# Output gates between the steps of the first two chains of an RWKV and HGRN layer

## The chip, the core and the metric

One core of a Trainium2 chip runs the whole program in one launch. Its engines each have an instruction queue of their own and work through it in order: TensorE (PE: matrix products into PSUM), VectorE (DVE), ScalarE (ACT: activations and PSUM copies), GpSimd (POOL), and SyncE (SP), which issues the large loads. They meet at semaphores. The metric is the device time of one execution in microseconds; everything is fp32.

## The reference, cut to what matters

Two blocks run one after the other on 256 tokens of width 1024. The change touches only the first, which mixes three branches and gates them:

```python
p_lat = (_layer_norm(h_x) * (1.0 + sc_l) + sh_l) @ w_in        # latent tokens
p_ctx = (_layer_norm(h_ctx) * (1.0 + sc_c) + sh_c) @ w_in      # context tokens
pv_l, u_l, fh_l, g_l = _split_proj(p_lat)                      # g_l: 1024 columns, latent only
y_rl   = _rwkv_branch(shift3(u_c), shift3(u_l), ...)           # D_RWKV = 384, two directions
o_hl   = _hgrn_branch(fh_c, fh_l, ...)                         # D_HGRN = 384, two directions
pool_l = _pool_branch(pv_l, ...)                               # D_POOL = 256
mix_l  = concatenate([pool_l, y_rl, o_hl]) * silu(g_l)
new_x  = _layer_norm(ALPHA * h_x + gt_l * (mix_l @ w_out)) * ln_g + ln_b
```

The second block (two transformer layers with three kinds of attention) takes `new_x`; its code is the same in both kernels but for line numbers.

## The kernel before, in words

Feature columns lie on the 128 partitions in tiles, tokens along the free axis, context in columns 0 to 255 and latent in 256 to 511. `D_RWKV` and `D_HGRN` are three tiles each, so both recurrences run for `j` = 0, 1, 2 (`JT`). Weights come in chunks of 2 MB through a ring of three slots (`FIRST` lists them with their slots); SP waits for `chunks_used` and loads in list order.

The recurrences are cut into *streams* of short steps, named by a letter in `GROUPS`. For each `j`: E prepares RWKV (gates, scans, decays, keys), S computes scores, L the full triangles, I inverts a triangular matrix by doubling in six levels of two steps (products `i` and `x`, each needing a copy of the one before), C walks the chain of four chunks in two steps each (`rhs`, then `u` and `s`), Y reads out, H is HGRN (token transposes, "diag", levels 0 to 6, "cross", output), Q and N normalise the HGRN and RWKV outputs, M is the output product of the last round. T is the tail of the projection: HGRN columns ("fh" and two chunks as seven products instead of eight), pool ("pv", "pool", "pmix"), the gain, and four gate products g0 to g3.

`order_of_streams` writes one string of letters. All engines walk this string in the same order (`run_streams`), each doing its own part of a step, so a letter's place fixes the place of the work in all queues at once. PSUM banks are dealt out in that order by pools: "tail" and "rwkv" share four banks, "prepare" has two, "hgrn" two; a product waits until its bank has been emptied.

Names that come up later: `xt` the modulated tokens, `mix` the gates and then the gated branches (1024 columns in eight tiles), `xh`, `xth`, `nd`, `n6` the four quarters of ring slot 0 in which the inverse works, `xf` the inverse in full, `rh` and `ru` ScalarE's copies of `rhs` and `u`, which the next product needs, `sw`, `cl`, `km`, `la` the decays and keys in slot 1, `h_gates` and `h_ready` the semaphores of HGRN's inputs, `zeroed` that of cleared corners. In the profile, L1579 is a gate product, L1147 an HGRN level, L1035/L1039 the chain's `rhs`, L1050 its `u`, L1058/L1060/L1062 its `s`, L951/L960 the inverse, L1460 any transpose, L2009 any ScalarE copy, L1875/L1877/L1882 ScalarE's decays. An fp32 product is two passes on PE; the profile counts passes.

## Time and profile before

| | us |
|---|---|
| time, median of 3 runs | 1534.54 (1533.4 to 1536.74) |
| time of the profiled execution | 1532.59 |
| its span, first to last instruction | 1530.7 |
| PE busy | 1437.3 (94%) |
| VectorE busy | 817.2 (53%) |
| ScalarE busy | 343.4 (22%) |
| GpSimd busy | 279.2 (18%) |
| mean granted TensorE clock | 0.977 |

The first block ends at about 545 us of the span, the rest is the second block. Idle time in brackets in a timeline is that of the engine just before the row, with what ended it; a clock of 1.00 is 2.4 GHz and 0.50 is 1.2 GHz, the only two levels that the rows show.

### The profile page before, as it was taken

Reading aid. Unit: us, or ns where it says so; the run is one execution under the profiler, and the core shown is the slowest. Engines: PE = TensorE matmul, PEld = TensorE weight load, DVE = VectorE, ACT = ScalarE, POOL = GpSimd, SP = SyncE. Lnnn points to the kernel's source line nnn. Section 1 sums busy time; section 2 is a strip of 40 time slices with the busy share of each in tenths; the row PEclk is TensorE's granted clock in tenths of the full one; section 3 lists DMA queues with packets and bytes.
Section 4 is the critical chain, followed back from the end, with each engine's and each line's share of the span. In section 5 each row is a group of like instructions: output and inputs, shape, how many; then the busy total and the mean of one; then the engine's idle time right before and its main releaser. Section 6 shows DMA issues by size and latency. Waiting matters only on the chain.

```text
span 1530.7 us, 30975 instructions
## 1 busy us (share of the span) xinstructions
PE 1437.3 (94%) x13455; PEld 1274.5 (83%) x13455; DVE 817.2 (53%) x1494; ACT 343.4 (22%) x728; POOL 279.2 (18%) x144
## 2 busy tenths in 40 slices
PE   5999978798798999999999999999999999999998
PEld 2757867576678789998888999999899888899986
DVE  2342245555743268667534666534866743466643
ACT  1103133633422231043400121002003340012100
POOL 3404001000000027753200000003875220000000
PEclk7999989899899999999999999999999999999999
DMA  9532210000003435433334444455453334344451
GB/s 360 178 114 105 82 56 3 3 2 4 17 3 112 121 115 179 174 141 120 116 129 147 165 166 166 167 171 174 156 179 117 111 111 164 129 159 173 164 185 59
DMA packets 101239, 191.30 MB, mean 125 GB/s; under 512 B 8648, under 2 KB 17568, under 8 KB 100976
## 3 DMA queue, kind: packets, MB, share of 16 engines
q1 hardware_dynamic: 99728, 187.39, 35.3%
q8 instruction: 107, 1.75, 0.5%
q0 software_dynamic: 928, 1.26, 0.3%
q10 hardware_dynamic: 448, 0.66, 0.2%
q14 instruction: 28, 0.23, 0.0%
HBM read 187.32 MB, written 1.05 MB: 123 GB/s over the span
## 4 chain that ended last, share of the span: by engine, by line
PE 73%; issue 14%; PEld 3%; DVE 3%; DMA 2%; DVEq 1%; ACT 1%; ACTq 1%; POOLq 1%; POOL 0%; SPq 0%; PEldq 0%
PE psum L1408 16%; PE psum L1269 14%; PE psum L1244 12%; PE psum L1405 6%; PE psum L1528 3%; PE psum L1265 3%; PE psum L876 3%; PEld psum L1547 2%; PE psum L1579 2%; PE psum L1460 2%; PE psum L1547 2%; PE psum L960 1%; DMA arena<-in_mod_w 1%; PE psum L951 1%; PE psum L1329 1%
## 5 line engine op out<-in xcount | busy, mean ns | idle before, releaser
L2009 ACT ACTIVATE arena<-psum 128x512 f32<-128x512 f32 (+5 forms) x248 | 118.5, 493 | 652.2 <-PE psum L1269 109.5
L1269 PE MATMUL psum<-arena 128*128 128x128 f32 x2240 | 261.4, 276 | 2.6 <-DVE arena L2606 1.4
L1269 PEld LDWEIGHTS psum<-arena 128*128 128x128 f32 x2240 | 254.3, 192 | 11.4 <-issue 8.0
L1408 PEld LDWEIGHTS psum<-arena 128*128 128x128 f32 x2240 | 250.4, 192 | 0.1
L1408 PE MATMUL psum<-arena 128*128 128x128 f32 x2240 | 250.5, 275 | 0.0
L1244 PE MATMUL psum<-arena 128*128 128x256 f32 x896 | 195.6, 379 | 0.0
L1244 PEld LDWEIGHTS psum<-arena 128*128 128x128 f32 x896 | 169.2, 189 | 24.7 <-issue 0.3
L831 POOL TENSOR_TENSOR arena<-arena 128x1024 f32<-128x1024 f32 x12 | 28.3, 2355 | 520.6 <-DMA arena<-in_w_in 503.8
L1405 PE MATMUL psum<-arena 128*128 128x256 f32 x448 | 97.0, 379 | 0.0
L1405 PEld LDWEIGHTS psum<-arena 128*128 128x128 f32 x448 | 84.9, 190 | 11.8
L1547 PE MATMUL psum<-arena 128*128 128x256 f32 x336 | 73.5, 380 | 1.1 <-issue 1.1
L1547 PEld LDWEIGHTS psum<-arena 128*128 128x128 f32 x336 | 63.5, 190 | 12.4 <-issue 3.9
L2872 DVE TENSOR_TENSOR arena<-arena 128x1024 f32<-128x1024 f32 x28 | 34.3, 1227 | 63.9 <-PE psum L1405 30.8
L876 PE MATMUL psum<-arena 128*128 128x256 f32 x256 | 56.7, 378 | 3.5 <-DVE arena L2317 3.5
L1460 PE MATMUL psum<-arena 128*128 128x128 f32 (+1 forms) x307 | 47.4, 298 | 12.6 <-DMA arena<-in_c_ctx 4.6
L876 PEld LDWEIGHTS psum<-arena 128*128 128x128 f32 x256 | 48.2, 189 | 10.6 <-issue 3.8
L1528 PE MATMUL psum<-arena 128*128 128x256 f32 (+1 forms) x176 | 56.1, 477 | 0.5 <-issue 0.4
L1460 PEld LDWEIGHTS psum<-arena 128*128 128x128 f32 (+1 forms) x307 | 38.8, 154 | 19.9 <-issue 6.5
L1528 PEld LDWEIGHTS psum<-arena 128*128 128x128 f32 x176 | 33.1, 190 | 23.5 <-issue 21.1
L1265 PE MATMUL psum<-arena 128*128 128x256 f32 x224 | 49.3, 380 | 0.0
L1265 PEld LDWEIGHTS psum<-arena 128*128 128x128 f32 x224 | 42.1, 190 | 6.4 <-issue 0.7
L951 PE MATMUL psum<-arena 64*64 64x64 f32 x1152 | 39.0, 220 | 7.7 <-issue 7.4
(402 smaller groups left out, 1992.9 us busy)
## 6 DMA issues: line engine op xcount, KB each, us to landing
arena<-in_w_in SPq DMA_DIRECT2D x33, 2048.0 KB, 8.2
arena<-in_w_up SPq DMA_DIRECT2D x16, 2048.0 KB, 8.4
arena<-in_w_down SPq DMA_DIRECT2D x16, 2048.0 KB, 7.9
arena<-in_w_out SPq DMA_DIRECT2D x6, 2048.0 KB, 8.5
arena<-in_w_branch SPq DMA_DIRECT2D x6, 2048.0 KB, 7.7
arena<-in_mod_w SPq DMA_DIRECT2D x5, 2048.0 KB, 13.8
arena<-in_w_in SPq DMA_DIRECT2D x3, 1024.0 KB, 6.6
arena<-in_mod_w SPq DMA_DIRECT2D x2, 1024.0 KB, 6.6
```

The lines of the kernel that those rows point to most:

```text
L876: mm = pe.matmul(b[:, i * T:(i + 1) * T], w[:, k, c0 + i * P:c0 + (i + 1) * P], raw[:, k, :], start=k == 0 and i == 0, stop=k == KT - 1, s ...
L951: mm = pe.matmul(b[o, u * HALF:(u + 1) * HALF], left(u, r), right[r, u, :], start=True, stop=True)
L1244: mm = pe.matmul(b[:, i * T:(i + 1) * T], w[:, k, c:c + P], src[:, k, :], start=k == 0, stop=k == ks - 1)
L1265: mm = pe.matmul(b[:, 0:T], right[:, k, :], left[:, k, :], start=k == 0, stop=k == half - 1)
L1269: mm = pe.matmul(b[:, n * P:(n + 1) * P], left[:, k, n * P:(n + 1) * P], right[:, k, :], start=k == 0, stop=k == half - 1)
L1405: mm = pe.matmul(b[:, 0:T], right[:, k, :], left[:, k, :], start=first and k == 0, stop=last and k == half - 1, skip_group_check=True)
L1408: mm = pe.matmul(b[:, n * P:(n + 1) * P], left[:, k, n * P:(n + 1) * P], right[:, k, :], start=first and n == 0 and k == 0, stop=last and ...
L1460: return pe.transpose(dst, src, ident[0:n, 0:n])
L1528: mm = pe.matmul(b[:, n0:512], w[:, k, c0:c0 + P], xt[:, k, n0:512], start=k == 0, stop=k == KT - 1)
L1547: mm = pe.matmul(b[:, n * T:(n + 1) * T], left[:, k, n * P:(n + 1) * P], right[:, k, :], start=k == 0, stop=k == half - 1)
L2009: return act.activation(dst, src, ACT.Copy, scale=scale)
L2872: dve.tensor_tensor(s1, w21, w22, ALU.add)
```

## The change

1. The gates leave T. They become a stream G of eight steps for `j` = 0 and 1: in each chain four tiles of 128 columns, each in two halves of four products. Their weights come as eight loads of 512 KB into the four quarters of ring slot 0 as the inverse of that `j` frees them. The silu is taken tile by tile.
2. `xt` becomes two tiles, `xt_c` and `xt_l`; the latent one stays alive until the second chain, so products over both are 256 columns wide, twice. `mix` is gone: gated branches lie in `mixed`, in places of HGRN inputs already read.
3. The string of letters is written out. The first preparation (E, steps 2 to 7) stands beside T's HGRN columns; two steps, in which ScalarE makes HGRN's gates, move from E to H. More of H for `j` = 0 falls behind the first scores. Q for `j` moves one round later for `j` = 0 and 1.
4. In E, VectorE subtracts the middle of a block from the running sum (512 columns), so that ScalarE takes the decays in whole pieces instead of pieces of 128 with a bias each.
5. The inverse's diagonal blocks are copied into `xf` after level 5 instead of in level 6.
6. The rotary angles move from T into M; the pool product waits in `us[:, 3]` for its gates; clearing starts earlier with a semaphore of its own for the corners; the second constant load waits for the last chunk of this block.

```diff
-         ("w_in", 0, 256, 0), ("w_in", 3200, 3712, 2), ("w_in", 3712, 4224, 0),
+         ("w_in", 0, 256, 0),
          ("w_out", 0, 512, 1), ("w_out", 512, 1024, 0)]
+GATE_COLUMNS = 3200
+GATE_TILES = ((2, 3, 5, 6), (0, 1, 4, 7))
...
-TAIL = "TTETETTTTTTTTETTEETEHTETEHTHTHTEHEH"
+TAIL = "TTETETEEEETEETTTHTTTTHETHTHTH"
+ROUNDS = ("SHSHSILHIHILHIHILHIHLHIEIEHIEHIEIEIEECGECGHCGHCGEHCGHCGHCGHCGY",
...
-            turns += list(f"IEQ{n}IEQ{n}IEQ{n}IEIEQ{n}EQ{n}IEQ{n}" + "CECHCHECHCHECHCHC" + "Y")
...
+                if n == 13:
+                    for j, tiles in enumerate(GATE_TILES):
+                        for m, t in enumerate(tiles):
+                            if m == 0:
+                                rw.wait_filled(sp, f"i51_{j}")
+                            elif m == 1:
+                                rw.wait_filled(sp, f"i61_{j}")
+                            elif m == 2:
+                                rw.wait_emptied(sp, f"x61_{j}")
+                            c = GATE_COLUMNS + t * P
+                            sp.dma_start(gate_w[m], rows_of(a["w_in"][0], 0, KT, c, c + P)).then_inc(sem(f"gate{m}_landed"), 16)
...
+        def gates_tensor(pe, take_bank):
+
+            for j, tiles in enumerate(GATE_TILES):
+                for m in range(len(tiles)):
+                    b = take_bank(ep, f"g{m}_{j}")
+                    pe.wait_ge(sem(f"gate{m}_landed"), 16 * (j + 1))
+                    for k in range(KT):
+                        mm = pe.matmul(b[:, 0:T], gate_w[m][:, k, :], xt_l[:, k, :], start=k == 0, stop=k == KT - 1)
+                        if k == KT // 2 - 1:
+                            yield
+                    mm.then_inc(ep.filled, 1)
+                    yield
...
-                    n0 = T if t < JT else 0
-                    for k in range(KT):
...
-                        mm = pe.matmul(b[:, n0:512], w[:, k, c0:c0 + P], xt[:, k, n0:512], start=k == 0, stop=k == KT - 1)
+                    for n0, x in ((T, xt_l),) if t < JT else ((0, xt_c), (T, xt_l)):
+                        for k in range(KT):
...
-                    w = use_chunk(pe, 14)
-                    gate(2, w)
-                    yield
-                    gate(3, w)
-                    used()
-                    yield
...
-                for c in range(4):
-                    q = slice(c * P, (c + 1) * P)
-                    act.activation(sw[:, d, q], sw[:, d, q], ACT.Exp, scale=-DECAY, bias=dmid[:, d, c:c + 1])
...
+                act.activation(sw[:, d, :], sw[:, d, :], ACT.Exp, scale=-DECAY)
+                act.activation(pl[:, d, :], cl[:, d, T:2 * T], ACT.Exp, scale=-DECAY)
...
+                    emptied(ep, act.activation(mixed[t], bank(ep, f"g{m}_{j}")[:, 0:T], ACT.Silu))
...
+                dve.tensor_tensor(blocks_of(c), blocks_of(c), m.unsqueeze(2).to_broadcast([P, 4, P]), ALU.subtract)
...
-                    if l == 6:
-                        for r in HALVES:
-                            dve.tensor_copy(xf[r, d, :, r], xh[r, d])
...
+                if l == 5:
+                    for d in range(2):
+                        for r in HALVES:
+                            dve.tensor_copy(xf[r, d, :, r], xh[r, d])
```

PE's queue from the pool columns ("pv", L1601) to the first transposes of the score stage, before; 128x256 x16 are gate products (L1579), 64x64 x16 HGRN products:

```order
L1601 MATMUL psum<-arena 128x256 x16
L1579 MATMUL psum<-arena 128x256 x16
L1460 MATMUL psum<-arena 128x128 x8
L1615 MATMUL psum<-arena 64x128 x8
L1579 MATMUL psum<-arena 128x256 x16
L1147 MATMUL psum<-arena 64x64 x16
L1627 MATMUL psum<-arena 64x256 x4
L1632 MATMUL psum<-arena 128x2 x8
L1147 MATMUL psum<-arena 64x64 x16
L1579 MATMUL psum<-arena 128x256 x16
L1460 MATMUL psum<-arena 128x128 x4
```

The same place in the changed kernel; L1630 is "pv", L1177 the HGRN products, and L917, at its head, the bonus product of the preparation:

```order
L917 MATMUL psum<-arena 128x256 x2
L1630 MATMUL psum<-arena 128x256 x16
L1497 MATMUL psum<-arena 128x128 x8
L1641 MATMUL psum<-arena 64x128 x8
L1177 MATMUL psum<-arena 64x64 x16
L1650 MATMUL psum<-arena 64x256 x4
L1655 MATMUL psum<-arena 128x2 x8
L1177 MATMUL psum<-arena 64x64 x16
L1497 MATMUL psum<-arena 128x128 x24
L1177 MATMUL psum<-arena 64x64 x16
```

Between two HGRN products there is now no gate product; the 20 score transposes stand in one row with HGRN's four.

PE's queue at the start of the first chain, before: `rhs` (L1035), `u` (L1050), two `s` (L1058, L1062), HGRN's transposes (L1460), the next `rhs`:

```order
L1035 MATMUL psum<-arena 128x64 x4
L1050 MATMUL psum<-arena 128x64 x4
L1058 MATMUL psum<-arena 128x128
L1062 MATMUL psum<-arena 128x128
L1058 MATMUL psum<-arena 128x128
L1062 MATMUL psum<-arena 128x128
L1460 MATMUL psum<-arena 128x128 x8
```

And in the changed kernel, where L1052, L1067, L1075, L1079 are the same products and L1136 is half a gate tile:

```order
L1052 MATMUL psum<-arena 128x64 x4
L1136 MATMUL psum<-arena 128x256 x4
L1067 MATMUL psum<-arena 128x64 x4
L1075 MATMUL psum<-arena 128x128
L1079 MATMUL psum<-arena 128x128
L1075 MATMUL psum<-arena 128x128
L1079 MATMUL psum<-arena 128x128
L1136 MATMUL psum<-arena 128x256 x4
L1497 MATMUL psum<-arena 128x128 x8
```

Each of a chain's eight steps is followed by such a half.

## Rows read from the trace of the kernel before

**Rows 1.** Busy time by stretch: start:end, us, engines' busy us, PEclk, DMA share, GB/s
```profile
183.70:252.80 69.10, 57.07 (x628) 48.16 (x632) 27.30 (x65) 27.08 (x53) 6.19 (x4) 0.93 0.18 62
252.80:296.20 43.40, 38.69 (x1226) 32.75 (x1220) 26.48 (x59) 18.86 (x35) 0.00 (x0) 1.00 0.02 4
296.20:331.80 35.60, 27.21 (x335) 24.23 (x333) 22.61 (x56) 14.95 (x45) 0.00 (x0) 0.81 0.01 2
331.80:387.60 55.80, 47.74 (x1466) 39.98 (x1464) 32.31 (x69) 24.82 (x45) 0.56 (x1) 1.00 0.05 14
387.60:424.80 37.20, 26.93 (x335) 24.01 (x333) 23.61 (x59) 15.78 (x46) 0.00 (x0) 0.82 0.01 2
463.00:466.00 3.00, 1.99 (x77) 1.91 (x69) 1.21 (x3) 0.00 (x0) 0.00 (x0) 1.00 1.06 405
```
**Rows 2.** Timeline of PE, gates and HGRN: start, us, what, passes, [idle before]
```profile
193.03 7.17 PE L1579 MATMUL psum<-arena 128*128 128x256 f32 x32 [2.15 <-DMA arena<-in_w_in]
...
219.17 1.13 PE L1147 MATMUL psum<-arena 64*64 64x64 f32 x32 [6.23 <-DVE arena L2517]
220.23 9.70 PE L1579 MATMUL psum<-arena 128*128 128x256 f32 x32
...
231.77 7.17 PE L1579 MATMUL psum<-arena 128*128 128x256 f32 x32
...
243.37 0.69 PE L1147 MATMUL psum<-arena 64*64 64x64 f32 x32 [0.61 <-DVE arena L2548]
244.00 1.09 PE L1460 MATMUL psum<-arena 128*128 128x128 f32 x8
```
**Rows 3.** Timeline of VectorE: the keys of the first preparation
```profile
214.57 0.69 DVE L2362 TENSOR_TENSOR arena<-arena 128x512 f32<-128x512 f32 x1 [4.38 <-ACTq L2012]
```
**Rows 4.** Timeline of PE in the first chain
```profile
303.21 1.94 PE L1050 MATMUL psum<-arena 128*128 128x64 f32 x8 [5.77 <-ACT arena L2009]
...
306.85 0.79 PE L1062 MATMUL psum<-arena 128*128 128x128 f32 x2 [1.16 <-ACT arena L2009]
...
308.29 1.91 PE L1460 MATMUL psum<-arena 128*128 128x128 f32 x8
...
319.27 0.69 PE L1147 MATMUL psum<-arena 64*64 64x64 f32 x32 [0.73 <-issue]
319.89 1.10 PE L1050 MATMUL psum<-arena 128*128 128x64 f32 x8
```
**Rows 5.** Timeline of PE at the start of the second chain
```profile
395.68 1.94 PE L1050 MATMUL psum<-arena 128*128 128x64 f32 x8 [6.97 <-DVE arena L2432]
```
**Rows 6.** PE by line and form, 40 to 240 us: count | busy us, mean ns | idle
```profile
L1547 PE MATMUL psum<-arena 128*128 128x256 f32 x336 | 73.5, 380 | 1.1 <-issue 1.1
L1528 PE MATMUL psum<-arena 128*128 128x512 f32 x80 | 34.9, 593 | 0.4 <-issue 0.4
...
L1528 PE MATMUL psum<-arena 128*128 128x256 f32 x96 | 21.4, 381 | 0.1
```
**Rows 7.** VectorE by line and form, 270 to 300 us
```profile
L2339 DVE TENSOR_TENSOR arena<-arena 128x512 f32<-128x512 f32 x2 | 1.4, 692 | 0.1
```
**Rows 8.** ScalarE by line and form, 296 to 308 us
```profile
L1875 ACT ACTIVATE arena<-arena 128x128 f32<-128x128 f32 x8 | 2.7, 393 | 0.1
L1882 ACT ACTIVATE arena<-arena 128x128 f32<-128x128 f32 x8 | 2.6, 390 | 0.1
L1877 ACT ACTIVATE arena<-arena 128x128 f32<-128x128 f32 x4 | 1.6, 388 | 0.0
L1868 ACT ACT_TABLE_LOAD x1 | 1.3, 1283 | 0.1
...
L1868 ACT ACTIVATE arena<-arena 128x512 f32<-128x512 f32 x1 | 0.6, 629 | 0.0
```
**Rows 9.** Timeline of PE, a stop in the third inverse
```profile
468.17 0.48 PE L951 MATMUL psum<-arena 64*64 64x64 f32 x3 [3.19 <-issue]
```
**Rows 10.** DMA issues: what, count, KB each, median us to landing
```profile
arena<-in_w_in SPq DMA_DIRECT2D x4, 512.0 KB, 4.0
```

236 lines of the change are left out of this document (120 added, 116 removed), and 3 rows, old and new, of the table GROUPS.

## Prediction

> **What bounds the kernel now.** I read first the busy times of five stretches between the last HGRN weight product and the end of the second chain [rows 1]. TensorE (PE) is busy for 57.07 of 69.10 us, 38.69 of 43.40, 27.21 of 35.60, 47.74 of 55.80 and 26.93 of 37.20. VectorE, the next one, is never above two thirds. So the kernel is bound by PE's in-order queue and by the places where it stands still; a second loss is the clock, whose mean is 1.00 in the two inverse stretches but 0.81 and 0.82 in the two chains and 0.93 in the first stretch. Then I read PE's own timeline for where it stands. In the first stretch four gate products stand as full work between HGRN and preparation steps; one waits 2.15 us for its weights, one HGRN product waits 6.23 us for VectorE, and the gate product behind that wait takes 9.70 us where the next takes 7.17: it runs at the lower clock level [rows 2]. The 6.23 us come from VectorE, which itself stood 4.38 us for ScalarE's decays of the first preparation [rows 3]. In the chain, PE stands 5.77 us before the first state product and 1.16 us before its follower, then 0.73 between two steps [rows 4]; one more wait of 0.6 us makes the sum of that stretch, 8.4 us. The second chain opens with a stop of 6.97 us [rows 5].
>
> **Stretch one, from the last HGRN product to the first score stage's end.** The change takes the four gate products out: 7.17 (the pattern of two), 9.70 and 7.17 us, so 31.2 us of the 57.07 [rows 1, 2]. 25.9 us of PE work remain. One HGRN step (state and level 3) no longer fits ahead of the inverse and moves behind it: thirty-two passes of 64x64 (0.69 us) and eight of 128x128 (1.09) [rows 2], so 24.1. The weight wait of 2.15 us goes with the loads. The 6.23 us go too, because the first preparation's scans, norms, decays and keys now lie beside the HGRN weight products, where PE has 224 passes of its own, 49 us by the mean of their kind [rows 6], and VectorE and ScalarE mostly wait. What is late next is VectorE on the HGRN steps: it must finish the pool's two copies, then four scalings and two products before "diag" can start. Nothing big covers these steps any more. I price five uncovered HGRN and score steps by the stops that PE has today where only a small product stands between two of them, 0.61 us [rows 2], plus about 1.5 us for the first of them, so 4.5 us. The stretch becomes 24.1 + 4.5 = 28.6 us instead of 69.1: 40.5 us less. The bounds of the added standing are zero and 4.5 plus the whole 6.23 that is there today.
>
> **Small costs ahead of it.** Tokens are now two tiles, so each product 512 columns wide becomes two of 256. 80 passes at 34.9 us (0.436 each) become 160; the 96 passes of 256 columns give 21.4 us, 0.223 each, so 35.7: 0.8 us more, and 1.1 at the highest rate seen, 7.17/32 [rows 2, 6]. I take 1.1. Gain so far 39.4 us. VectorE's work for the first preparation must not hold the first HGRN product's banks: by my count of its instructions it ends three products of 3.5 us into it (16 passes each, [rows 6]), and PE needs the first bank back after four; cover 3.5 us, and what is over that would cost one for one.
>
> **First inverse.** One HGRN step more (1.8 us of PE, as above) and the output step at its end instead of in the middle; the first output norm leaves, but its one product filled a gap. VectorE has one subtraction more in each scan step, 0.69 us [rows 7], against two tiny ones gone. I take 2.2 us lost.
>
> **The chains.** Each gets four gate tiles in eight halves. A half is eight passes of 256 columns, 7.17/4 = 1.79 us, so 14.3 us of PE work in each chain [rows 2]. What it covers: the first half stands exactly in the stop of 5.77 us. The stop itself shrinks: ScalarE's decays, now 20 pieces of 128 columns for two directions (2.7 + 1.6 + 2.6 us busy, so 3.4 for one, a little less in a row since they overlap), become two pieces of 512 (0.63 each) and one of 256 (between 0.39 and 0.63) for a direction, some 1.3 us less ahead of the copies that PE waits for [rows 8]; the output norm's two activations of 256 columns, 0.9 us between the same bounds, leave the first chain; the inverse's block copies on VectorE are made a step earlier and its last ones no longer queue behind the wait for the key norm. 5.77 - 1.8 - 1.3 - 0.9 leaves 1.7 us; 1.16 stays; the two small stops vanish under gate halves. So 2.8 us of standing instead of 8.4. The clock: the state product takes 1.94 us here and 1.10 later, eight transposes 1.91 against 1.09 [rows 2, 4]; over the slow part I count 3.1 us of PE work given back if the stop no longer pulls the clock down. First chain: 27.2 - 3.1 + 14.3 + 2.8 = 41.2 us, 5.6 us more than today. Second chain: 6.97 - 1.8 - 1.3 leaves 3.9, plus 1.16, so 5.1 us of standing; with a stop as long as this I give back only half the clock loss: 26.9 - 1.5 + 14.3 + 5.1 = 44.8 us, 7.6 us more [rows 1, 5].
>
> **The rest.** Second inverse: the longer scan step on VectorE, 0.7 us. Third inverse: the second tile's output norm is added, with two table loads on ScalarE of 1.28 us each [rows 8] beside PE work; 1 us. The rotary angles move into the last chain, where ScalarE has to load a table and do two sines between two copies: 0.5 us. The second constant load now waits for the output weights' last use, which is still long before its readers; the clearing of the corner tiles starts earlier; the gates' Silu needs one table in each chain, with no other function between: nothing.
>
> **Loads.** The gate weights come as eight loads of 512 KB. One of that size lands in 4.0 us at the median, and each is issued at least one inverse or chain step before its half, so PE doesn't wait for data [rows 10]. But the trace has one stop of 3.19 us in which PE waits for nothing the profile shows, in the third inverse, just as a load runs at 405 GB/s with the DMA engines full [rows 1, 9]. I read it as late instructions. Eight short loads now fall into such stages, two of them in the middle of the inverse's small products. I charge half such a stop, 1.6 us. The Trainium skill ("Runtime: NRT & Kernel Launch", section "Instruction fetch mechanics") says that fetch is prefetched by a DMA queue of its own and hidden by the rate of issue; by that rule this term would be 0 and the time 1.6 us lower. The row speaks against the rule where the DMA engines are full.
>
> **Sum.** 39.4 - 2.2 - 5.6 - 0.7 - 7.6 - 1.5 - 1.6 = 20.2 us. The profiled execution took 1532.59 us for a span of 1530.7, 2 us below the median 1534.54 of the three runs; the difference is taken from the median: 1514.3 us, said as 1514.
>
> **Rivals.** (1) *Late instructions.* Every gate load stops PE as the one in [rows 9] does: 8 x 3.19 = 25.5 us instead of 1.6, so 3.7 us slower than before, 1538. It decides from seven such stops of the eight ((20.2 + 1.6)/3.19 = 6.8). Against it: these loads are a quarter as long. 0.05. (2) *VectorE becomes the bound of stretch one.* The 6.23 us stop comes back under another name, and with it the lower clock as today (9.70 - 7.17 = 2.5 us): gain 11.5, time 1523. For it: VectorE is busy nearly without a pause from the pool copies to the first score masks. 0.15. (3) *The clock falls in the first score stage or stays down in both chains.* Only transposes and 64x64 products stand there now. A fall as in the first chain is 0.19 x 35.6/0.5 = 13.5 us at half speed [rows 1]; one more of these, or both chains without the give-back, costs about 5: 1519. For comparison, the stretch of the second inverse begins with 20 transposes and has a mean of 1.00 [rows 1]. The Trainium skill ("TensorE: Matmul & The Clock Gate", section "Part 4: PE-mode transpose") says that transposes do not count as busy in the same way, which is for this rival; that row is against it. 0.12. (4) *The halves fill better than that.* Full clock in both chains, no late instructions, 2 us less standing in stretch one: 5 us more gain, 1509. 0.13. (5) *It doesn't overlap.* The halves wait for their weights, because the third and fourth load of a chain start only when the inverse's last copy is done: a stop of up to 4.0 us in each chain [rows 10] and the first half's cover lost: gain 9, 1525. 0.03. The forecast itself has 0.52.
>
> **Numbers.** Range 1505 to 1525: it leaves out the slower rival, part of (5), and better than 1505. Only (1) gives a time above 1531, and I add 0.02 for a mechanism I don't see; 0.2% (3 us) is about what a measurement of this kernel can tell from no change. Faster 0.90, same 0.03, slower 0.07.
>
> **What the new profile would show.** Right: the first score products about 39 us earlier; a first chain of some 41 us with gate halves of 1.8 us in it, a stop before the first state product under 2 us, and a clock mean near 1.00; a second chain of some 45 us; everything behind the last chain as before, shifted. Wrong: a stop above 4 us before an HGRN product ahead of the inverse (rival 2), gate halves of 3.6 us (rival 3), stops of over 1 us with nothing named beside gate loads (rival 1), or a gate product that waits for a DMA (rival 5).

## The result and the profile after

The changed kernel takes 1526.47 us (median of 15 runs, 1519.13 to 1534.27) where the kernel before takes 1537.23 us (median of 15 runs beside them): ratio 0.9921, 95% interval 0.9899 to 0.9943. By the ratio that is 12 us of gain (10.8 by the two medians) where the forecast said 20, and the time is 1.5 us above the top of its range. Three later comparisons of the same two kernels gave ratios of 0.9873 (0.9844 to 0.9902), 0.9895 (0.9861 to 0.9930) and 0.9888 (0.9858 to 0.9918), so 19.5, 16 and 17 us. The profiled execution has a span of 1523.0 us against 1530.7.

The stages of the changed kernel, as windows of the trace of its first profile. The columns are start:end, length, busy us of PE, its weight loads, VectorE, ScalarE and GpSimd with their counts, mean granted clock, DMA share and GB/s. They answer to [rows 1]:

```profile
187.11:214.80 27.69, 23.59 (x453) 20.46 (x453) 16.08 (x40) 9.16 (x19) 5.30 (x3) 0.94 0.01 3
214.80:262.23 47.43, 39.53 (x1269) 33.98 (x1264) 28.34 (x63) 17.43 (x33) 0.00 (x0) 1.00 0.08 22
262.23:304.14 41.91, 40.57 (x399) 35.40 (x397) 22.86 (x57) 13.79 (x33) 0.00 (x0) 0.92 0.11 30
304.14:362.43 58.29, 49.99 (x1467) 42.14 (x1465) 32.84 (x68) 24.82 (x45) 0.00 (x0) 0.94 0.07 19
362.43:407.81 45.38, 40.43 (x398) 35.08 (x396) 24.26 (x60) 15.52 (x37) 0.00 (x0) 0.92 0.10 28
407.81:465.00 57.19, 46.89 (x1459) 40.75 (x1457) 30.43 (x64) 23.48 (x39) 0.00 (x0) 0.96 0.12 40
464.98:509.33 44.35, 44.20 (x265) 39.32 (x265) 10.16 (x30) 11.88 (x27) 0.00 (x0) 0.94 0.27 95
```

They are stretch one, first inverse, first chain, second inverse, second chain, third inverse, last chain. In both moved chains PE is now busy for all but 1.3 and 5.0 us, where it stood for 8.4 and 10.3. But the clock column isn't 1.00 where it was to be: 0.92 in both chains (from 0.81 and 0.82), and 0.94 in the second inverse and the last chain, which had 1.00. Set against the forecast (the length before plus its term), in us:

| stage | before | forecast | after |
|---|---|---|---|
| start to the first preparation product | 119.5 | 120.6 | 121.8 |
| up to the last HGRN product | 64.2 | 64.2 | 65.3 |
| stretch one | 69.1 | 28.6 | 27.7 |
| first inverse | 43.4 | 45.6 | 47.4 |
| first chain | 35.6 | 41.2 | 41.9 |
| second inverse | 55.8 | 56.5 | 58.3 |
| second chain | 37.2 | 44.8 | 45.4 |
| third inverse | 55.7 | 56.7 | 57.2 |
| last chain, to the last output products | 41.3 | 41.8 | 44.3 |
| all behind | 1008.9 | 1008.9 | 1013.7 |
| loads and late instructions | | 1.6 | |

The large terms are right within 1 us. The 12.5 us that are missing in this profile lie in many stages, 4.8 of them where nothing was changed. The waits of the two chains answer to [rows 4, 5]. PE's timeline in the changed kernel (start, us, line, shape, count, [idle before it and what ended it]):

```profile
263.89 3.73 PE L1136 MATMUL psum<-arena 128*128 128x256 f32 x8
267.41 1.81 PE L1067 MATMUL psum<-arena 128*128 128x64 f32 x8
...
351.99 1.22 PE L1111 MATMUL psum<-arena 128*128 128x256 f32 x2 [2.80 <-DVE arena L2481]
...
368.93 1.94 PE L1067 MATMUL psum<-arena 128*128 128x64 f32 x8 [3.61 <-ACT arena L2038]
...
372.48 3.15 PE L1136 MATMUL psum<-arena 128*128 128x256 f32 x8
```

L1067 is the first state product. In the first chain its stop of 5.77 us is gone altogether (forecast: 1.7 left), in the second 3.61 is left of 6.97 (forecast: 3.9). But in the first chain the gate half ahead of it takes 3.73 us instead of 1.9: it runs at 1.2 GHz, and so it fills the stop by being slow. It did not start the fall: the clock mean is 0.55 already from 262.2 to 263.8 us, in the `rhs` products ahead of it, just behind the end of the inverse. The kernel before has its fall at the same place. There the stop of 5.77 us begins at 297.44, when the `rhs` products end, and the clock is down before that (the second row is the window 297.0 to 297.5 us, clock 0.55):

```profile
296.21 1.23 PE L1035 MATMUL psum<-arena 128*128 128x64 f32 x8
297.00:297.50 0.50, 0.44 (x3) 0.25 (x2) 0.00 (x0) 0.50 (x1) 0.00 (x0) 0.55 0.00 0
```

So the forecast's picture, a stop that pulls the clock down, doesn't hold in the first chain. In the second chain of the kernel before the fall comes behind the start of the stop (388.7), between 389.0 and 389.5 us.

### The profile page after: what moved, and what is told of

Same layout as the page of the kernel before. It is cut to its first block, busy times and chain, and to the rows that moved or that the text cites. A ratio compares the mean times of both kernels' runs of the same rounds, so it can differ in the third digit from the quotient of the medians.

```text
span 1523.0 us, 31114 instructions
## 1 busy us (share of the span) xinstructions
PE 1441.3 (95%) x13535; PEld 1292.0 (85%) x13535; DVE 829.0 (54%) x1495; ACT 332.1 (22%) x688; POOL 281.1 (18%) x144
## 4 chain that ended last, share of the span: by engine, by line
PE 89%; DVE 3%; DMA 2%; issue 2%; ACT 2%; DVEq 1%; ACTq 1%; SPq 0%
PE psum L1445 16%; PE psum L1306 14%; PE psum L1281 13%; PE psum L1442 6%; PE psum L1584 5%; PE psum L894 4%; PE psum L1565 4%; PE psum L1302 3%; PE psum L968 2%; PE psum L1497 2%; PE psum L977 2%; PE psum L1136 2%; PE psum L1157 2%; DMA arena<-in_mod_w 1%; PE psum L1366 1%
## 5 line engine op out<-in xcount | busy, mean ns | idle before, releaser
L1306 PEld LDWEIGHTS psum<-arena 128*128 128x128 f32 x2240 | 255.3, 192 | 11.9 <-issue 8.0
L1445 PEld LDWEIGHTS psum<-arena 128*128 128x128 f32 x2240 | 250.4, 192 | 0.1
L1281 PE MATMUL psum<-arena 128*128 128x256 f32 x896 | 195.6, 379 | 0.0
L1281 PEld LDWEIGHTS psum<-arena 128*128 128x128 f32 x896 | 169.2, 189 | 24.7 <-issue 0.3
L1442 PE MATMUL psum<-arena 128*128 128x256 f32 x448 | 97.0, 379 | 0.0
L1442 PEld LDWEIGHTS psum<-arena 128*128 128x128 f32 x448 | 84.9, 190 | 11.8
L1584 PE MATMUL psum<-arena 128*128 128x256 f32 x336 | 73.5, 380 | 1.2 <-issue 1.2
L1584 PEld LDWEIGHTS psum<-arena 128*128 128x128 f32 x336 | 63.5, 190 | 11.8 <-issue 3.2
L894 PE MATMUL psum<-arena 128*128 128x256 f32 x256 | 58.2, 386 | 3.5 <-DVE arena L2333 3.5
L894 PEld LDWEIGHTS psum<-arena 128*128 128x128 f32 x256 | 49.3, 194 | 11.1 <-issue 3.8
L1565 PE MATMUL psum<-arena 128*128 128x256 f32 x256 | 57.2, 383 | 0.5 <-issue 0.4
L1565 PEld LDWEIGHTS psum<-arena 128*128 128x128 f32 x256 | 48.7, 192 | 9.9 <-issue 3.0
L1497 PE MATMUL psum<-arena 128*128 128x128 f32 (+1 forms) x307 | 44.0, 284 | 13.2 <-DMA arena<-in_c_ctx 4.9
L1497 PEld LDWEIGHTS psum<-arena 128*128 128x128 f32 (+1 forms) x307 | 35.7, 145 | 20.8 <-issue 7.3
L1302 PE MATMUL psum<-arena 128*128 128x256 f32 x224 | 49.3, 380 | 0.0
L1302 PEld LDWEIGHTS psum<-arena 128*128 128x128 f32 x224 | 42.1, 190 | 6.4 <-issue 0.7
```

Source lines behind the costliest of these rows:

```text
L894: mm = pe.matmul(b[:, i * T:(i + 1) * T], w[:, k, c0 + i * P:c0 + (i + 1) * P], raw[:, k, :], start=k == 0 and i == 0, stop=k == KT - 1, s ...
L1281: mm = pe.matmul(b[:, i * T:(i + 1) * T], w[:, k, c:c + P], src[:, k, :], start=k == 0, stop=k == ks - 1)
L1302: mm = pe.matmul(b[:, 0:T], right[:, k, :], left[:, k, :], start=k == 0, stop=k == half - 1)
L1306: mm = pe.matmul(b[:, n * P:(n + 1) * P], left[:, k, n * P:(n + 1) * P], right[:, k, :], start=k == 0, stop=k == half - 1)
L1442: mm = pe.matmul(b[:, 0:T], right[:, k, :], left[:, k, :], start=first and k == 0, stop=last and k == half - 1, skip_group_check=True)
L1445: mm = pe.matmul(b[:, n * P:(n + 1) * P], left[:, k, n * P:(n + 1) * P], right[:, k, :], start=first and n == 0 and k == 0, stop=last and ...
```

## The same kernel, four profiles

Before any theory of single stages, the changed kernel was run unchanged again (e0 and e11, and later e15).

> The changed kernel unchanged, to see which parts of its profile come back. Theory one (the lost gain is in the change): the stage lengths of the changed kernel repeat within 0.5 us: first inverse 47.4, first chain 41.9, second inverse 58.3, second chain 45.4, third inverse 57.2, last chain 44.3 us, and the clock falls at the same seven places. Rival (chance between executions): the 3.0, 1.0, 1.8 and 2.0 us that the profile lost behind the second chain come out otherwise here, by over 1 us each, and the falls of the clock near 464 and 524 us are not all there. Time 1523 to 1529 in both.

> The changed kernel unchanged once more, beside the two versions of this call. Theory (TensorE's standing repeats, its clock does not): from the last product of 512 columns' tokens to the last output product TensorE stands 37 to 41 us, as in the two profiles so far (37.0 and 39.9), of which 15 are named issue, and is busy 341 to 345 us, 1.7 to 7 us of single stages being moved about by falls of the clock. Rival (the first profile had other stops): standing outside 36 to 42 us. Time 1520 to 1528.

Measured: 1520.89 and 1520.65 us (6 runs each), spans 1518.4 and 1527.3; a third repeat, e15 below, gave 1519.87 and 1519.1. One window per kernel, from the start of the last row of L1565 (L1528 before; products on the tokens, ahead of the HGRN weight products) to the first of the last output products (L1670; L1652 before), holds all that the change touches behind the start. Kernel before:

```profile
127.10:521.78 394.68, 342.17 (x5931) 293.18 (x5930) 185.90 (x425) 138.01 (x291) 18.72 (x11) 0.94 0.11 38
```

The changed kernel, its first profile:

```profile
129.44:509.33 379.89, 342.04 (x5947) 296.21 (x5946) 195.26 (x426) 127.10 (x251) 20.29 (x10) 0.96 0.12 38
```

e0_again, e11_again and e15_again:

```profile
127.40:508.56 381.16, 340.51 (x5948) 293.78 (x5946) 199.36 (x426) 127.11 (x251) 20.87 (x10) 0.96 0.12 38
```
```profile
132.28:516.93 384.65, 341.67 (x5947) 294.97 (x5946) 198.94 (x426) 127.16 (x251) 20.10 (x10) 0.96 0.12 38
```
```profile
132.33:507.32 374.99, 338.57 (x5947) 292.44 (x5946) 194.54 (x426) 126.94 (x251) 19.85 (x10) 0.97 0.12 39
```

Length less PE's busy time is PE's standing: 52.5 us before, then 37.9, 40.7, 43.0 and 36.4, mean 39.5. Busy: 342.2 before, 340.7 on average after. So the window is 14.5 us shorter: 13.0 of standing and 1.5 of busy time. The forecast's terms for it come to 21.3: 14.1 of standing and 7.2 of busy time (2.6 of the gate passes, which ran at the lower clock once, and 3.1 and 1.5 that the chains were to give back). **The standing came out; the clock didn't.** Behind this window the four profiles have 1013.7, 1009.8, 1010.4 and 1011.8 us, against 1008.9, though nothing there is changed: in three of them the clock is at its lower level for 3 to 4 us near 525, after a stop of 3.5 us that the kernel before has too. The spread ahead of the window (127.4 to 132.3) comes for the most part before the token products, which start at 44.7 to 49.0 us. The expectation that the falls come back at the same places was wrong: near 350 and 464 us they are in some profiles and not in others.

By stages, in us (profiles in the order first, e0, e11, e15):

| stage | forecast | four profiles | mean less forecast |
|---|---|---|---|
| up to the window | 128.2 | 129.4, 127.4, 132.3, 132.3 | 2.2 |
| HGRN weight products | 56.6 | 57.7, 63.1, 64.2, 57.7 | 4.1 |
| stretch one | 28.6 | 27.7, 28.5, 28.6, 27.8 | -0.5 |
| first inverse | 45.6 | 47.4, 47.1, 49.0, 47.3 | 2.1 |
| first chain | 41.2 | 41.9, 41.9, 41.8, 41.8 | 0.6 |
| second inverse | 56.5 | 58.3, 56.7, 57.1, 56.6 | 0.7 |
| second chain | 44.8 | 45.4, 46.2, 45.0, 46.4 | 0.9 |
| third inverse | 56.7 | 57.2, 56.1, 57.3, 55.9 | -0.1 |
| last chain | 41.8 | 44.3, 41.6, 41.6, 41.6 | 0.5 |
| all behind | 1008.9 | 1013.7, 1009.8, 1010.4, 1011.8 | 2.5 |

The largest difference is in the HGRN weight products, where the forecast had nothing; a section below is about it. The first chain is the other surprise: it takes 41.8 to 41.9 us whether its mean clock is 0.92 (first profile), 0.96 (e0, e15) or 1.00. This is e11, with the clock up:

```profile
274.92 1.95 PE L1136 MATMUL psum<-arena 128*128 128x256 f32 x8
278.32 1.08 PE L1067 MATMUL psum<-arena 128*128 128x64 f32 x8 [1.45 <-ACT arena L2038]
```

Its busy time is 38.0 us (forecast 38.4) and its standing 3.9 (forecast 2.8); in the first profile they are 40.6 and 1.3. What the passes give back at the higher clock comes back as waiting for ScalarE. In this chain the clock cost no length that the four profiles show.

## Experiments on the terms of the sum

**The split of the 512-column products.**

> The kernel before with one edit: each product of 512 columns split into two of 256, as the changed kernel has it (80 passes become 160). My sum: 1.1 us longer. Rival, from the trace of the changed kernel (first preparation product 2.33 us later): 2.3 us longer, the products between 60 and 119 us take 35 ns more each. Whole time 1.1 or 2.3 us above the kernel before; the profile's start of the first product of the tail tells it (119.5 before; 120.6 or 121.8).

```
-                    n0 = T if t < JT else 0
+                    for n0 in ((T,) if t < JT else (0, T)):
...
-  mm = pe.matmul(b[:, n0:512], w[...], xt[:, k, n0:512], ...)
+  mm = pe.matmul(b[:, n0:n0 + T], w[...], xt[:, k, n0:n0 + T], ...)
```

1535.89 us, ratio to before 0.9980 (0.9963 to 0.9997), no longer than before; from the first to the last of these products 83.0 us where it was 82.4, so 0.6 more. The four profiles of the changed kernel have 83.5, 82.7, 83.3 and 83.4 there, 0.3 to 1.1 more. So the forecast's 1.1 is of the right size, and 2.3 is too much: in the first profile 1.2 of it had gone by before the first of these products (45.96 us for 44.71).

**The gates' products and their loads.**

> The changed kernel with one pass of 256 columns for each gate tile instead of eight (56 of 64 passes are left out, so the gates' values are wrong); loads, waits and the order of steps stay. The passes are 56 x 0.224 = 12.5 us. Theory (the halves fill stops and keep the clock up): the two chains become shorter by much less than 12.5 us together, about 6, since the stops of 5.8 and 7 us and the low clock come back; time 1520. Rival (the halves cost their full length wherever they stand): 12.5 us shorter, time 1514. The stops of 1.2, 0.9, 0.6 and 0.5 us in the first inverse stay in both.

```
-                    for k in range(KT):
-                        mm = pe.matmul(b[:, 0:T], gate_w[m][:, k, :], xt_l[:, k, :], start=k == 0, stop=k == KT - 1)
-                        if k == KT // 2 - 1:
-                            yield
+                    yield
+                    mm = pe.matmul(b[:, 0:T], gate_w[m][:, KT - 1, :], xt_l[:, KT - 1, :], start=True, stop=True)
```

The expectation has a slip: one such product is two passes in the trace, so 112 passes and 25.1 us are left out, not 12.5. 1511.83 us, 9 below the changed kernel measured beside it (1520.89); the window above:

```profile
132.19:499.72 367.53, 320.58 (x5835) 277.99 (x5834) 195.24 (x426) 127.01 (x251) 20.10 (x10) 0.94 0.12 39
```

Of 25.1 us of passes only 12.6 are saved against the mean of four, 4.0 in the first chain and 8.0 in the second; 7.5 come back as standing (46.9 where it was 39.5) and the 5.0 that remain as slower passes (clock 0.94). So the halves do cover stops and hold the clock up, and cost half of their length, as forecast (13.2 of 28.6). The rival's "full length" falls.

> The changed kernel without its eight gate weight loads of 512 KB (the gates' products read what stands there, so the values are wrong); all passes stay. Theory (the stops named issue in the first two inverses go with instruction packets, not with gate loads): 3.8 us of such stops in the first inverse and 2.8 in the second stay within 0.5 us each; time equal, within 1 us. Rival (the loads delay instructions, the 1.6 us of my sum, or the start of the chains): the stops of 1.2 us or the wait of 1.32 us at 255 go, time 1.6 us or more shorter.

```
-                            sp.dma_start(gate_w[m], rows_of(...)).then_inc(sem(f"gate{m}_landed"), 16)
+                            sp.sem_inc(sem(f"gate{m}_landed"), 16)
```

e5 and, below, e4, e6 and e8 were measured beside the kernel before alone, so they are compared by their ratios to it; the changed kernel's are 0.9873 to 0.9921. e5: 1524.14 us, ratio 0.9921 (0.9892 to 0.9949), no better than with the loads. Its stops named issue sum to 14.4 us in the window, against 15.3 in the first profile and 15.0 in e0. In the first inverse the stops are 3.3 us without the loads and 3.5 to 3.9 with them. The loads cost nothing that shows; my 1.6 us for them was wrong.

**What the stops named issue are.** In the first inverse of the changed kernel no weight is loaded before 253 us, and still PE stands four times, about 3.8 us apart:

```profile
223.40 0.85 PE L968 MATMUL psum<-arena 64*64 64x64 f32 x21 [1.22 <-issue]
227.24 0.71 PE L995 MATMUL psum<-arena 64*128 64x128 f32 x8 [0.88 <-issue]
230.89 1.32 PE L968 MATMUL psum<-arena 64*64 64x64 f32 x39 [0.58 <-issue]
234.73 0.82 PE L1005 MATMUL psum<-arena 64*128 64x128 f32 x10 [0.53 <-issue]
```

The DMA view of 214 to 226 us (GB/s in 40 slices of 0.3 us) has three packets of the instruction queue, 16 KB each, and nothing else.

```profile
GB/s 0 55 0 0 0 0 0 0 0 0 0 0 0 0 0 0 0 0 0 0 0 0 55 0 0 0 0 0 0 0 0 0 0 0 0 55 0 0 0 0
DMA packets 3, 0.05 MB, mean 4 GB/s; under 512 B 0, under 2 KB 0, under 8 KB 0
q8 instruction: 3, 0.05, 2.1%
```

The Trainium skill ("Runtime: NRT & Kernel Launch", section "Instruction fetch mechanics") says that instructions come in blocks of 16 KiB and that their fetch is mostly hidden; the packets' size agrees, the second half doesn't in these stages. That PE waits for these packets is inferred from times: in windows of 0.25 us they are at 220.8, 224.5, 228.3 and 231.8 us, and the four stops end 2.6 to 3.0 us behind them. The test was to move the load that runs beside the long stop.

> The changed kernel, the first 2 MB load of the output weights issued one inverse step later (about 454 us in place of 445). Theory (an instruction packet of 16 KB is late when the DMA engines are full, and TensorE then stands for what the profile shows as issue): the stop of 2.6 to 2.9 us near 453 goes down to 0.5 to 1.2 us, as in the inverses without a load; a stop of over 1 us appears near 459 instead, where the next packet is due. Time equal to 3 us better than the changed kernel on this chip. Rival (the stop belongs to that place in the program): it stays at 2.6 to 2.9 us and nothing appears at 459; time equal, or up to 3 us worse if the first output product then waits for its weights.

```
                     rw.wait_filled(sp, f"akb1_{JT - 1}")
+                    rw.wait_filled(sp, f"i51_{JT - 1}")
```

```profile
451.76 0.57 PE L978 MATMUL psum<-arena 64*64 64x64 f32 x22 [0.42 <-issue]
459.89 0.86 PE L969 MATMUL psum<-arena 64*64 64x64 f32 x22 [4.10 <-issue]
```

(L978 and L969 are L977 and L968 of the changed kernel.) The stop before the first 22 passes, 2.90 us in the changed kernel (453.59), is 0.42; the next packet's stop, 0.43 there (459.27), is 4.10. The packets themselves are at 451.0 and 457.0 us in the changed kernel and at 449.3 and 457.3 here; all four stops end 2.3 to 2.6 us behind their packet. So the load decides which stop is long, and a packet that falls into a load at 400 GB/s costs some 2.5 to 3.7 us more than one outside a load. The time, 1528.66 us (0.9940, 0.9918 to 0.9963), is no better. Cutting the load doesn't help either:

> The changed kernel, the first 2 MB load of the output weights cut into four of 512 KB, each issued after a later product of the last inverse, so that instruction packets find gaps. Theory (a packet is late only while the DMA engines are full): the stop of 2.6 to 2.9 us near 453 (4.1 us near 460 where the whole load came later) becomes two or fewer stops, each at most 1.5 us, and the issue stops of the third inverse fall from 6 to 4 us; time 2 us better. Rival (any traffic there delays a packet by its full length): stops sum to 6 us or more; time equal. If the last piece comes too late, the first output product waits up to 2 us for it.

```
+                        if q:
+                            rw.wait_filled(sp, f"{('', 't41', 'i51', 't51')[q]}_{JT - 1}")
+                        sp.dma_start(ring[:, s, 2 * q:2 * q + 2, ...], ...)
```

```profile
458.50 0.86 PE L974 MATMUL psum<-arena 64*64 64x64 f32 x22 [3.28 <-issue]
```

1525.14 us (0.9919, 0.9891 to 0.9947); the stop at 453 is gone and one of 3.28 stands at the next packet (456.3 us). The issue stops of the third inverse sum to 5.4 us, where the four profiles of the changed kernel have 4.9 to 5.7. Traffic in pieces of 512 KB delays a packet as well; my theory's bound of 1.5 us falls.

## Experiments on the clock

> The changed kernel with spare passes of 256 columns (their results are overwritten) in places where TensorE stands still: six before the first state product of the first two chains, three before the last corner products of each inverse, ten before the second sum of the first tile's output norm (stop of 2.80 us). Theory (the clock falls because TensorE stands still or runs only small products there): the falls of the clock at 262, 350, 368 and 463 us go or get shorter; each fall costs 1.5 to 3.5 us, the spare passes outside stops at most 9 x 0.22 + 2 x 1.3 = 4.6 us; time 4 us below to equal, 1519 to 1526. Rival (the clock falls whatever stands in these stops): falls stay, time 1 to 5 us above the changed kernel.

```
+            for _ in range(n):
+                pe.matmul(b[:, 0:T], cst("blocks"), xt_l[:, 0, :], start=True, stop=True)
...
+                if l == 6:
+                    spare(pe, bs[0], 3)
...
+                        if d == 0 and j < JT - 1:
+                            spare(pe, u, 6)
+                        rw.wait_emptied(pe, f"x6{d}_{j}")
```

1520.59 us, no better than the changed kernel measured beside it (1520.89), but at a mean clock of 0.990 over its runs instead of 0.986. In its profile the falls at 262, 368 and 463 us are gone. What the clock gave was paid out again:

```profile
350.07 6.27 PE L1013 MATMUL psum<-arena 128*128 128x256 f32 x20 [2.79 <-DVE arena L2492]
```

L1013 is the spare product: the ten of the norm step stand behind the stop, since the bank that they write is what PE waits for. So they were left out, and the others thinned.

> As e3, without the ten spare products ahead of the second norm sum (there they took 6.27 us, twenty passes, none of it inside the stop of 2.79 us, which came before them), and with fewer of the others: two (four passes, 0.9 us) before the last corner products of each inverse, one in the first chain, six (2.7 us) in the second. Theory (in e3 the higher clock was paid back by those 6.27 us): time 5 to 7 us below e3, about 1514 where the changed kernel gives 1521; mean clock over 0.986. Rival (a higher clock brings nothing because something else ends the stages): time equal to the changed kernel.

```
-                    spare(pe, bs[0], 3)
+                    spare(pe, bs[0], 2)
...
-                            spare(pe, u, 6)
+                            spare(pe, u, (1, 6)[j])
```

1522.69 us (0.9919, 0.9892 to 0.9946), not 1514: the rival's result, at a clock of 0.988. In its profile the issue stops of the third inverse are 5.6 us; in that of e3, where other instruction counts put the packets elsewhere, they were 2.1. Spare passes move the packets too, and a comparison of two such versions holds both effects; I can't part them further.

> The kernel before with spare products in the stops of its first two chains (10 and 12, at two passes of 0.22 us each: 4.5 and 5.4 us in the stops of 5.77 and 6.97) and two before the last corner products of each inverse. Theory (the low clock of these chains, 6.8 us of full-speed time lost in each, comes from the stops, and whatever fills them takes it away): each chain 4 to 6 us shorter, first chain 30.5, second 32; time 8 to 11 us below the kernel before, without any of the change's moves. Rival (the clock falls with the inverse's small products, before the stop): the falls stay and the time is equal or up to 2 us worse.

1536.90 us, ratio 0.9999 (0.9977 to 1.0020): no gain. In both chains the spare passes again stand behind a stop that waits for their bank, 4.64 us in the first (and 5.20 in the second):

```profile
300.98 6.36 PE L996 MATMUL psum<-arena 128*128 128x256 f32 x20 [4.64 <-DVE arena L2441]
```

The falls in the two chains get shorter but stay (mean clock 0.984 over the runs where it is 0.977 before), and the passes take as much time as they give back. It isn't the test that I meant: it says that a higher clock alone doesn't shorten the kernel if it is bought with passes that stand outside a stop. Where they stand inside:

> The pieces of e9 together with spare products where they stand inside stops: six (2.7 us) before the first state product of the second chain, three (1.5 us beside a stop of 0.83) before the last corner products of each inverse, six (2.7 us) in the stop of 3.5 us ahead of the first layer's products. Theory (low clock and late packets are what the changed kernel still loses): mean clock 0.988 or more, third inverse under 46 us, no fall behind 520 us; time 5 us below the changed kernel of this call. Rival (what the clock gives, the spare passes outside the stops and packets at other places take): within 2 us of the changed kernel at a higher clock, as e6.

```
+                if k == 0 and l == 0 and ready == "raw1_ready":
+                    spare(pe, pieces[0][0], 6)
```

1516.80 us (0.9866, 0.9836 to 0.9896) beside 1520.65 for the changed kernel, clock 0.991 beside 0.983, and no fall behind 520 us in its profile; the packets' stops in the third inverse are 4.9 us, not 4. The medians are 4 us apart and the intervals overlap, so this run alone doesn't show a gain. One stage shows it: the second chain, with six spare products in its stop, takes 42.9, 43.3 and 42.9 us in the profiles of e3, e6 and e10, against 45.0 to 46.4 in the four profiles of the changed kernel. The rows of e10 show why: the spare passes (L897) fill the stop, and no more than 0.18 us of it is left before the state product.

```profile
367.39 2.86 PE L897 MATMUL psum<-arena 128*128 128x256 f32 x12
370.43 1.08 PE L1084 MATMUL psum<-arena 128*128 128x64 f32 x8 [0.18 <-ACT arena L2055]
```

There the higher clock is worth 2 to 3 us; the first chain has 41.4 to 42.3 with or without spare passes.

## A stop that I had named and then priced at nothing

PE's timeline of e0_again has, among the HGRN products, what the first profile of the changed kernel doesn't have:

```profile
134.74 14.05 PE L1584 MATMUL psum<-arena 128*128 128x256 f32 x64 [0.26 <-issue]
152.29 12.32 PE L1584 MATMUL psum<-arena 128*128 128x256 f32 x48 [3.50 <-DVE arena L2224]
```

VectorE and GpSimd in the same profile, the keys of the first preparation and the sums over the third weight chunk:

```profile
142.47 0.69 DVE L2380 SCALAR_TENSOR_TENSOR arena<-arena 128x512 f32<-128x512 f32 x1
143.28 2.64 DVE L2376 TENSOR_TENSOR arena<-arena 128x512 f32<-128x512 f32 x1
145.84 2.84 DVE L2378 TENSOR_TENSOR arena<-arena 128x512 f32<-128x512 f32 x1
148.76 2.67 DVE L2380 SCALAR_TENSOR_TENSOR arena<-arena 128x512 f32<-128x512 f32 x1
151.55 0.69 DVE L2224 COPY arena<-psum 128x512 f32<-128x512 f32 x1
152.33 0.69 DVE L2226 TENSOR_TENSOR arena<-psum,arena 128x512 f32<-128x512 f32 x1
```
```profile
142.84 2.52 POOL L821 TENSOR_TENSOR arena<-arena 128x1024 f32<-128x1024 f32 x1 [11.12 <-DMA arena<-in_w_in]
145.51 2.62 POOL L823 TENSOR_TENSOR arena<-arena 128x1024 f32<-128x1024 f32 x1
148.09 2.79 POOL L824 TENSOR_TENSOR arena<-arena 128x1024 f32<-128x1024 f32 x1
151.06 2.59 POOL L826 TENSOR_TENSOR arena<-arena 128x1024 f32<-128x1024 f32 x1 [0.18 <-issue]
```

Operations with two inputs in the arena (SBUF) take 2.6 to 2.8 us instead of 0.69 while GpSimd is at its own, each ending 0.55 us behind one of them; those that read PSUM keep 0.69 beside GpSimd's fourth (152.33). The Trainium skill ("SBUF — State Buffer", section "Who interferes with whom") says that a VectorE instruction with two SBUF inputs contends with a GpSimd instruction that reads SBUF, and that the ports which the two share are an exclusive lock. The rows agree (2.64 for 0.69 us), and the page was there to be read before the forecast. GpSimd starts when its weights land, 142.8 us here, 146.1 in the first profile; there only one operation is caught (146.64, 2.68 us) and nothing stops. Counted from the start of the window of the section above, it is 15.4 and 15.5 us in e0 and e11, which have the stop, and 16.7 and 16.5 in the first profile and e15, which don't. e0, e4, e5, e10 and e11 have the stop (3.3 to 3.5 us), the other profiles with GpSimd's sums unchanged don't. In e0 and e11 the clock is at its lower level behind it too (near 153 and 156 us): that stage takes 63.1 and 64.2 us there, 57.7 in the other two.

> The changed kernel; GpSimd's sums over the third weight chunk wait until VectorE has written the first preparation's keys. In half of the profiles so far TensorE stands 3.3 to 3.5 us behind the fourth HGRN product, because three of VectorE's operations of 128x512 took 2.6 to 2.8 us in place of 0.69 while GpSimd was at its sums; in the others one took that long and there is no stop. Theory (GpSimd's sums slow VectorE's operations beside them, more of them the earlier the chunk lands): no VectorE operation over 1.3 us between 140 and 150 us, no stop behind the fourth product, 86.6 us from the last 512-column product to the first full scores in every profile; time 2 to 4 us below the changed kernel at the median. Rival (those operations are slow for another reason, such as the DMA traffic): slow operations and the stop stay, time equal or up to 1 us worse.

```
                     gp.wait_ge(s_slot[SLOT[n]], landed(n))
+                    if i == 2:
+                        gp.wait_ge(sem("e_keys"), 2)
```

> The changed kernel; GpSimd does the first sum of the second weight chunk four times instead of once (7 us more GpSimd work, from 126 to about 140 us, beside VectorE's scans and subtractions of the first preparation; nobody else waits for it). Theory: every VectorE operation of 0.69 us beside it takes 2.5 us or more, the keys are written 8 us or more later, the stop behind the fourth HGRN product is there in every execution and longer than 6 us; time 6 us or more above the changed kernel. Rival (no slowing by GpSimd): VectorE's times stay and the time is equal.

```
-                    gp.tensor_tensor(s1, w21, w22, ALU.add)
-                    gp.drain()
+                    for _ in range(4 if i == 1 else 1):
+                        gp.tensor_tensor(s1, w21, w22, ALU.add)
+                        gp.drain()
```

> The changed kernel once more on this chip, for comparison with e12 and e13: 1521 to 1526. The stop of 3.4 us behind the fourth HGRN product is there in some executions and not in others.

e12: 1517.89 us beside 1519.87 for the changed kernel; none of the six key operations is over 0.69 us and PE runs through. e14: 1531.96 us, 12 more, with VectorE and PE as follows.

```profile
144.36 0.68 DVE L2354 TENSOR_TENSOR arena<-arena 128x512 f32<-128x512 f32 x1
145.12 2.68 DVE L2356 TENSOR_TENSOR arena<-arena 128x512 f32<-128x512 f32 x1
147.87 2.68 DVE L2358 TENSOR_TENSOR arena<-arena 128x512 f32<-128x512 f32 x1
```
```profile
161.91 13.12 PE L1585 MATMUL psum<-arena 128*128 128x256 f32 x48 [11.08 <-DVE arena L2225]
```

The stop, 3.3 to 3.5 us where the changed kernel has it, is 11.08 us with 7 us more of GpSimd work: shown. (Not every operation is caught, one at 144.36 slips between two of GpSimd's.) e12's gain of 2 us alone is within the spread of its runs, so the price of the unchanged sums in the time is not shown; a stop of 3.4 us in half of the executions would give 1.7 (an estimate), and more where the clock falls after it.

> The wait of e12 with the spare products and the load in pieces of e10. Theory: the gains add, mean clock 0.99 or more, no stop behind the fourth HGRN product; 1514, or 7 us below the changed kernel. Rival (they overlap): no better than e10, 4 us below the changed kernel.

1514.71 us, ratio 0.9862 (0.9833 to 0.9892), clock 0.990: the median is 5 us below the changed kernel measured beside it (1519.87) and the lowest of all versions that do the whole work, though the intervals overlap here too. Together e10 and e13 (12 runs) have a mean 4.3 us below that of e11 and e15, the changed kernel measured beside them (12 runs), with a standard error of 1.9. How much of it the spare passes and the wait carry each isn't shown; the pieces brought nothing by themselves (e9).

## Why the forecast was right and where it failed

- **What bounds the kernel, and the stages.** PE's standing and its order set the time; stretch one came out at 27.7 us for 28.6 (28.1 in the mean of four), the chains at 41.8 and 45.7 (means) for 41.2 and 44.8, both stops as forecast or better. e2 shows that the halves cost half of their length, as the sum had it.
- **The first step that failed: the clock's give-back** (3.1 and 1.5 us in the chains, 2.6 in the gate product of stretch one), with the statement that everything behind the last chain stays. I read the low clock as the property of a few stops that the change removes ("if the stop no longer pulls the clock down"). In the first chain of the kernel before the clock fell before that stop began (297.0 and 297.44 us), and in three of the four profiles of the changed kernel it falls there again. Ahead of both places stand the inverse's 64x64 products and short stops; no run parts the two, so what starts the fall there stays open. In all of them it falls more often and for shorter times, also after stops that stay (2.80 us before L1111, 0.83 before the last corner products, 3.5 before the first layer). Over the window 1.5 us of busy time were given back instead of 7.2, and behind it 2.5 us more were spent on average. Not all of this is length: in the first chain slow passes fill what would be standing (41.8 us at a clock of 0.92 as at 1.00). The sum took clock and standing as two terms that add; there they replace each other.
- **The second: cover named, price left out.** "What is over that would cost one for one" was the right sentence about VectorE ahead of the first HGRN banks, and the sum had nothing for it. The count took VectorE's durations from stages where GpSimd rests. In five of the eleven profiles with GpSimd's sums unchanged the stop is there, 3.3 to 3.5 us. In the two of the four repeats that have it, the stage is 5.4 and 6.5 us longer than in the other two, so 3.0 us in the mean of four: the largest single part of what is missing. It isn't in the first profile, though, which misses the forecast as well.
- **A pass that moved.** The preparation's bonus product (two 256-column products, 1.10 us; L899 at 239.21 us before, L917 at 186.17 after) now stands at the end of the HGRN weight products. It adds 1.1 us to that stage in all four profiles; stretch one, which loses it, is 0.5 below its forecast.
- **Late instructions.** The sum had 1.6 us for the gate loads; they cost nothing (e5). The stops of the window are 14.1 us before and 15.3 after, and belong to dense small products and to the output weights' load. They did move: the first inverse has 3.8 us of them for 1.6 before (3.3 in e5, without the loads), stretch one 0.8 for 1.6. Rival (1) is out.
- **The split:** 1.1 in the sum, 0.6 in e1 and 0.3 to 1.1 in the changed kernel: right in size.
- **First inverse:** 4.0 us longer in the first profile, not 2.2 (4.3 in the mean of four). Of its standing, 2.2 us more are the packets' stops and 1.3 are a wait for ScalarE at 255.07 us that I hadn't priced.
- **Rivals.** Rival (3) has signs in the profiles: a gate half of 3.73 us and falls in the score stage in all four. Its price (1519) supposed both chains without their give-back; they are 1.6 us above forecast together. Rival (2) put VectorE's stop into stretch one, which came out; the stop is one stage earlier.
- **The ledger.** The four spans have a mean of 1522.0, 8.7 us below the one span before, where the forecast had 20.2. Of the 11.5 us that are missing, 5.7 are PE's busy time in the window (the clock), 1.1 its standing (the VectorE stop, 3.5 and 3.4 us in two of the four), 2.5 lie behind it and 2.2 ahead of it, where nothing but the split was changed. Both of these last hold chance, and so does the one profile of before: it took 1532.6 us, 4.6 less than the median of 15 runs. By the ratios the gain is 12 to 19.5 us. In the first comparison the changed kernel's mean clock was 0.982, in the later ones 0.986, 0.983 and 0.985; what makes it differ between them stays open, and with it why the first time lay above the range.

## What to carry to other kernels

When work is moved into stops, look first whether the clock falls before or behind the stop, and price it apart from the standing: list every stop that stays, and give each a fall of its own with a chance, instead of giving back the whole loss of the stretch. Where another engine sets a stage's length, a faster clock only turns busy time into waiting. When VectorE's work is moved, look at what GpSimd does at the new place, and take durations from rows where it is at work too. A single profile doesn't tell a 2 us term from chance; two or three profiles of the same kernel do, and cost little.

## What the hardware showed that I had not expected

- The list of the clock's falls is another in each of four profiles of one kernel. Some are in all of them, at the stop ahead of the second chain's first state product (1.9 to 3.6 us) and at the long stop of the third inverse (2.6 to 2.9 us); of the others none but those in the score stage is in all four, and they come with stops of 0.8 to 3.5 us ahead of them.
- PE's instructions come in 16 KB packets. Where it runs some 53 passes and as many weight loads per us (118 of each from 223.40 to 225.60 us), it stands 0.4 to 1.2 us at each packet; beside a load at 400 GB/s, 2.6 to 4.1 us, and the stop follows the load to the next packet.
- A spare product helps only if the bank it writes is free before the stop begins; at 350 us and in e8 it was the bank itself that PE waited for.
- VectorE's operations with two SBUF inputs take four times as long beside GpSimd's sums (2.68 for 0.69 us).
- The first chain's length (41.8 us) is the same at a mean clock of 0.92 and of 1.00.
